# Statistics and transposes of a streaming encoder kernel written into the matmul loops beside them

## The chip, the cores and the metric

The kernel runs on the 8 cores of one Trainium2 chip. Every core computes one of the 8 batch elements with the same program; the cores exchange nothing. The metric is the device time of the slowest core in microseconds (us). The engines of a core are named as the profile names them: PE (matmul), PEld (PE's weight loads), DVE (vector), ACT (scalar, activation functions), POOL and SP (both used here to issue DMAs).

## The reference

A trunk of four layers over a residual stream h of 2048 tokens by 1024 channels. Layers 0 and 1 have a gated MLP mixer (A), layers 2 and 3 a stick-breaking attention (B) whose keys and values are computed once after layer 1.

```python
for i in range(DEPTH):                       # DEPTH = 4, N_A = 2
    hn = rmsnorm(h, norm_g[i])
    if i < N_A:
        mix = gmlp_mixer(hn, ...)            # gelu(u) * spatial(layernorm(gelu(v))) * silu(gate) @ w_out
    else:
        if k_sh is None:
            kv = rmsnorm(h, kv_norm_g) @ w_kv        # once
        q, gate = jnp.split(hn @ b_w_in[i - N_A], 2, axis=-1)
        o = stick_breaking(q, k_sh, v_sh)
        mix = (o * jax.nn.silu(gate)) @ b_w_out[i - N_A]
    h = h + mix
    h = h + jax.nn.sigmoid(h @ ple_gate_w[i]) * (p[i] @ ple_w[i])    # "PLE"
return rmsnorm(h, final_g)
```

rmsnorm needs for each token the mean square of its 1024 channels; layernorm in mixer A needs mean and variance over 2048 channels.

## The kernel before

The stream lies in SBUF as `H`, 16 tiles of 128 tokens by 1024 channels, f32. All work goes by layer and, in a layer, by half (`hf`): 8 token tiles (`ii`) each. There is no scheduler: the order in the source is the order on each engine, and a small class puts the semaphore waits between engines by named regions. An instruction that waits holds up all that is behind it on its engine.

A half of a layer goes through these stages:

- **Norm** (`phase_norm`, L402 to L422). SP loads the gain vector into `GB`, the buffer that the two `TA` tiles of the other stages also use, so this DMA waits for their last user. ACT squares the 8 tiles with a running sum (L407), DVE, ACT (a square root, L413) and DVE (L414) make 8 reciprocal norms of them, then for each tile DVE scales it into bf16 (L418, two `HN` buffers), PE transposes it in 8 pieces of 128 by 128 (L428) into a PSUM bank, and ACT copies it into `HT` (L430).
- **Mixer A**, layers 0 and 1 (`phase_A`). The V projection: for 4 column blocks `c` and 8 tiles, 8 matmuls (L468) and a Gelu on ACT (L471) into `X`. Then the layer norm statistics on DVE: for each tile 4 bn_stats (L478) and a bn_aggr (L480), a few small steps for all tiles (L481 to L485), and the spatial stage (L491 to L510). Then U and gate (L524 to L545), and the output projection WO in two column halves `dc`: for each tile 16 matmuls (L560) and a DVE addition into `H` (L564).
- **Mixer B**, layers 2 and 3 (`phase_B`). For the first head Q and gate are projected (L681), DVE moves Q out (L686), ACT takes an exponential of the gate (L691); then attention runs through all heads (Z matmuls L748, two ACT functions L761 and L763, and so on), with the projections of the next head fed in between. The output projection BO: 8 matmuls (L852) and an addition (L856) per tile and `dc`.
- **PLE** (`phase_ple`, L570 to L612). POOL issues the load of the input embedding `PT`. For each tile DVE casts `H` to bf16 (L576), PE transposes, ACT copies into `HT`. Then for two column halves and 8 tiles 8 gate matmuls (L596) and 2 matmuls of the embedding (L601), a Tanh on ACT (L605) and two DVE steps into `H` (L607, L611).
- After layer 1, **keys and values** (`phase_kv`): the same norm with another gain, K (L631) and V (L645, L648), for both halves.

The weights come in units of 512 KB through a ring of 4 slots (`RING`), 7 in mixer A (three more lie in `X`). POOL issues these DMAs in the order of use, as early as a slot is free; a unit's DMA waits on POOL's queue for the matmuls that last read its slot, and all behind it waits too. In PLE the first `dc` needs three units: two of the gate weight and `sw`, which holds the embedding's weight and is first read by L601.

PSUM has 8 banks, taken in turn (6 during attention). The final norm (L860 on) makes statistics of its own.

Of the kernel before, what the change touches and what calls it, by code (L numbers as in the profile page):

```python
# [11 lines left out]
S = 2048  # L12
# [205 lines left out]
def build(layers=(0, 1, 2, 3), final=True, dbg=False):  # L218
# [62 lines left out]
    SML = sb("SML", [128, 64], F32)  # L281
    ST = SML[:, 0:24]
# [29 lines left out]
    rST = Reg(); rMV = Reg(); rSV = Reg()  # L312
    rX = [Reg(f"X{i}") for i in range(8)]
# [88 lines left out]
    def phase_norm(goff, hf):  # L402
        sc.dma("sp", GB[:, :], vecs_d[:, goff:goff + 1024], "gb", writes=rGBL)
        for ii in range(8):
            i = hf * 8 + ii
            hb = ii % 2
            sc.op("act", lambda e: e.activation(out=HN[hb][:, :], in_=H3[:, i, :], func=AF.Square,  # L407
                                                 accum_out=SS[:, i:i + 1]),
                  reads=[rH[i]], writes=[rHN[hb], rSS])
# [4 lines left out]
        sc.op("dve", lambda e: e.reciprocal(out=RS[:, sl], in_=RS[:, sl]), reads=[rRS], writes=[rRS])  # L414
        for ii in range(8):
            i = hf * 8 + ii
            hb = ii % 2
            sc.op("dve", lambda e: e.scalar_tensor_tensor(out=HN[hb][:, :], in0=H3[:, i, :], scalar=RS[:, i:i + 1],  # L418
                                                           in1=GB[:, :], op0=ALU.mult, op1=ALU.mult),
                  reads=[rH[i], rRS] + rGBL, writes=[rHN[hb]])  # L420
            transpose_tile(HN[hb], rHN[hb], 8, lambda k: HT3[:, k, ii * 128:(ii + 1) * 128], [rHT[ii]],
                           HT3[:, :, ii * 128:(ii + 1) * 128])  # L422
# [9 lines left out]
    def phase_A(l, hf):  # L432
        if True:
# [115 lines left out]
            if l == 0 and hf == 0:  # L549
                dump("GAT", X[:, 0:16384], rX)  # L550
            for dc in range(2):
# [3 lines left out]
                for ii in range(8):  # L555
                    i = hf * 8 + ii
                    b = bank()
                    for k in range(16):
# [6 lines left out]
                          reads=[rPS[b], rH[i]], writes=[rH[i]])  # L565
        if l == 0 and hf == 0:
# [3 lines left out]
    def phase_ple(l, hf):  # L570
        sc.dma("pool", PT3[:, :, :], pT_d[l * 128:(l + 1) * 128, :].rearrange("p (k t) -> p k t", t=S)[:, :, hf * HALF:(hf + 1) * HALF],
               "pt", writes=rPTL)
        for ii in range(8):
            i = hf * 8 + ii
            hb = nxt("hn", 2)
            sc.op("dve", lambda e: e.tensor_copy(out=HN[hb][:, :], in_=H3[:, i, :]), reads=[rH[i]], writes=[rHN[hb]])  # L576
            transpose_tile(HN[hb], rHN[hb], 8, None, [rHT[ii]], HT3[:, :, ii * 128:(ii + 1) * 128])
# [3 lines left out]
        for dc in range(2):  # L581
# [9 lines left out]
            for ii in range(8):  # L591
# [8 lines left out]
                for k in range(2):  # L600
# [11 lines left out]
                      reads=[rTA[ta], rH[i]], writes=[rH[i]])  # L612

# [37 lines left out]
    def phase_B(l, hf):  # L651
        if True:
            SCALE = 1.0 / np.sqrt(128.0)

            phase_norm(VOFF[f"ng{l}"], hf)
            bank_set[0] = [0, 1, 2, 3, 6, 7]
# [185 lines left out]
            bank_set[0] = list(range(8))  # L842
            for dc in range(2):
# [3 lines left out]
                for ii in range(8):  # L847
                    i = hf * 8 + ii
                    b = bank()
                    for k in range(8):  # L850
# [6 lines left out]
                          reads=[rPS[b], rH[i]], writes=[rH[i]])  # L857
        phase_ple(l, hf)
# [61 lines left out]
```

How the kernel before makes its waits and increments, by code:

```python
    def _wait(self, eng, toks):  # L58
        best = {}
        for t in toks:
            if t is None:
                continue
            assert t.sem is not None, f"unresolved token from {t.eng} needed by {eng}"
            key = t.sem
            if key not in best or best[key].val < t.val:
                best[key] = t
        for key, t in best.items():
            if self.seen[eng].get(key, 0) >= t.val:
                continue
            self.E[eng].wait_ge(t.sem, t.val)
            self.seen[eng][key] = t.val
# [23 lines left out]
    def op(self, eng, fn, reads=(), writes=(), signal=True):  # L95
        self._wait(eng, self._deps(eng, reads, writes))
        inst = fn(self.E[eng])
        tok = Tok(eng)
        if signal:
            if self.cnt[eng] >= SEM_CHUNK:
                self._newsem(eng)
            self.cnt[eng] += 1
            inst.then_inc(self.sems[eng], 1)
            tok.sem = self.sems[eng]
            tok.val = self.cnt[eng]
            for p in self.pending[eng]:
                p.sem = tok.sem
                p.val = tok.val
            self.pending[eng] = []
        else:
            self.pending[eng].append(tok)
        self._mark(tok, reads, writes)
        return tok
# [1 line left out]
    def dma(self, q, out, in_, semname, reads=(), writes=()):  # L115
# [3 lines left out]
        ent = self.dsem[semname]  # L119
        ent[1] += 16
        self.E[q].dma_start(out=out, in_=in_).then_inc(ent[0], 16)
        tok = Tok("dma:" + semname)
```

## Time and profile before

| | before |
|---|---|
| median of 3 runs | 3742.37 us (3739.89 to 3862.1) |
| the profiled execution, its own time | 3738.83 us |
| span of its slowest core, from first to last instruction | 3737.6 us |
| spans of all 8 cores | 3723.3 to 3737.6 us |
| PE busy | 2675.5 us, 72% of the span |
| DVE busy | 1957.3 us, 52% |
| ACT busy | 1759.9 us, 47% |
| mean granted PE clock | 0.851 to 0.853 of full speed |

The profile is read in this order. The chain that ended last tells which engine the end of the program hangs on. The timeline of single stages then tells where PE stands still, for how long, and on which instruction of which engine it waits: a row gives the start, the duration, the engine, the line, the operation, output and input, how many instructions were merged, and in brackets the idle time of the engine before it with what ended it. The table of windows gives busy time and granted PE clock for a stretch. Landing times of DMAs come from the view of the tile that they write.

### The profile page before, as it was taken

The page shows a single profiled execution, that of the slowest core. Times are in us where ns is not written, and L with a number is a line of the kernel's source. Part 1 is how long each engine was busy: PE and PEld are TensorE (multiplying, and loading weights), DVE is VectorE, ACT ScalarE, POOL GpSimd, SP SyncE. Part 2 cuts the span into 40 slices and gives each one's busy share as a digit, 9 for nine tenths or more (in the row PEclk, how much of TensorE's full clock was granted, in tenths as well). Part 3 has the DMA queues.
Part 4 walks back from the last instruction along what each step waited for, and adds up shares of the span by engine and source line. Part 5 has one row for each costly group of instructions (what it writes and reads, how often), then busy time and mean ns, then how long its engine had stood idle before and what let it go on. Part 6 is the DMA issues. An engine that isn't in the chain of part 4 may idle for free.

```text
span 3737.6 us, 44708 instructions; the slowest of 8 cores (3723.3 to 3737.6 us)
## 1 busy us (share of the span) xinstructions
PE 2675.5 (72%) x12352; PEld 1188.6 (32%) x12352; DVE 1957.3 (52%) x3222; ACT 1759.9 (47%) x3164; POOL 136.7 (4%) x247
## 2 busy tenths in 40 slices
PE   1659984698648985599886676777685667677772
PEld 1224432343324442244342233222232223222230
DVE  1335324344334344353337765777756774778753
ACT  2233143322333143331435544888835553788852
POOL 0000000000000000000000000000000000000000
PEclk9759986699858987599887788999997788899996
DMA  6305431244303422053231112000021103000012
GB/s 167 45 0 74 68 57 23 51 68 70 63 1 51 68 57 45 1 77 64 55 64 18 18 30 50 12 12 7 12 40 37 20 12 62 12 12 12 12 29 101
DMA packets 43311, 157.14 MB, mean 42 GB/s; under 512 B 4672, under 2 KB 4800, under 8 KB 42560
## 3 DMA queue, kind: packets, MB, share of 16 engines
q0 software_dynamic: 36016, 126.50, 20.6%
q1 hardware_dynamic: 7056, 27.79, 2.2%
q8 instruction: 109, 1.79, 0.2%
q14 instruction: 130, 1.06, 0.1%
HBM read 272.37 MB, written 8.39 MB: 75 GB/s over the span
## 4 chain that ended last, share of the span: by engine, by line
PE 54%; DVE 18%; ACT 11%; issue 11%; DMA 2%; SPq 1%; DVEq 1%; ACTq 0%; POOLq 0%
PE ps L524 6%; PE ps L596 6%; PE ps L529 6%; PE ps L560 6%; PE ps L468 5%; PE ps L681 4%; ACT EE L761 3%; PE ps L504 3%; PE ps L507 3%; ACT LP L763 3%; PE ps L852 3%; DVE LSUM L794 3%; DVE TAA L705 3%; DVE SML L478 2%; DVE TAA L494 2%
## 5 line engine op out<-in xcount | busy, mean ns | idle before, releaser
L763 ACT ACTIVATE LP<-EE 128x512 bf16<-128x512 f32 (+3 forms) x640 | 362.0, 566 | 93.1 <-DVE LSUM L794 1.3
L794 DVE TENSOR_TENSOR LSUM<-LSUM,LP 128x512 f32<-128x512 f32 (+3 forms) x576 | 335.5, 582 | 130.8 <-ACT LP L763 111.9
L761 ACT ACTIVATE EE<-ps 128x512 f32<-128x512 f32 (+3 forms) x640 | 338.3, 529 | 110.7 <-PE ps L752 76.6
L784 ACT ACTIVATE AT<-ps 128x512 bf16<-128x512 f32 (+3 forms) x640 | 332.3, 519 | 110.9 <-PE ps L775 108.9
L504 PE MATMUL ps<-X 128*128 128x128 bf16 x512 | 147.2, 288 | 319.1 <-DVE X L496 319.1
L770 PE MATMUL ps<-LP,CST 128*128 128x512 bf16 (+3 forms) x640 | 236.6, 370 | 187.6 <-ACT LP L763 186.5
L775 PE MATMUL ps<-LSUMB,CST 128*128 128x512 bf16 (+2 forms) x576 | 223.0, 387 | 196.0 <-DVE LSUMB L797 194.3
L430 ACT COPY HT<-ps 128x1024 bf16<-128x1024 bf16 x144 | 140.3, 1028 | 428.0 <-PE ps L428 425.9
L681 PE MATMUL ps<-HT,RING 128*128 128x512 bf16 x1024 | 301.5, 415 | 0.2 <-ACT HT L430 0.2
L797 DVE CAST LSUMB<-LSUM 128x512 bf16<-128x512 f32 x576 | 245.6, 426 | 99.7 <-DVE LSUM L794 81.1
L428 PE MATMUL ps<-CST,HN 128*128 128x128 bf16 x1152 | 120.3, 269 | 220.7 <-DVE HN L418 197.7
L806 PE MATMUL ps<-AT,X 128*128 128x512 bf16 (+3 forms) x640 | 242.8, 379 | 13.4 <-ACT AT L784 12.1
L748 PE MATMUL ps<-PT,X 128*128 128x512 bf16 (+3 forms) x640 | 237.3, 371 | 20.3 <-DVE PT L686 20.1
L705 DVE RECIPROCAL TAA<-TAA 128x128 f32<-128x128 f32 x256 | 242.2, 946 | 7.5 <-DVE TAA L705 0.9
L494 DVE TENSOR_TENSOR TAA<-TAA,OGT 128x512 f32<-128x512 f32 x128 | 87.8, 686 | 253.5 <-ACT TAA L491 253.5
L539 DVE SCALAR_TENSOR_TENSOR TBB<-TAA,ps 128x512 bf16<-128x512 f32 x128 | 87.9, 687 | 233.0 <-ACT TAA L537 233.0
L596 PE MATMUL ps<-RING,HT 128*128 128x512 bf16 x800 | 196.5, 386 | 18.2 <-DMA RING<-wts 18.2
L121 POOL DMA_DIRECT2D RING<-wts x169 | 94.1, 560 | 2899.9 <-PE ps L748 1103.2
L478 DVE BATCH_NORM_STATS2 SML<-X 128x6 f32<-128x512 bf16 x128 | 88.8, 694 | 198.8 <-ACT X L471 185.9
L510 ACT CAST X<-ps 128x512 bf16<-128x512 f32 x128 | 75.0, 586 | 244.4 <-PE ps L507 244.4
L770 PEld LDWEIGHTS ps<-LP,CST 128*128 128x128 bf16 x640 | 64.5, 101 | 364.7 <-issue 352.4
L504 PEld LDWEIGHTS ps<-X 128*128 128x128 bf16 x512 | 53.7, 105 | 381.2 <-issue 325.3
(103 smaller groups left out, 4236.8 us busy)
## 6 DMA issues: line engine op xcount, KB each, us to landing
RING<-wts POOLq DMA_DIRECT2D x169, 512.0 KB, 5.8
X<-wts POOLq DMA_DIRECT2D x63, 512.0 KB, 6.7
H<-x SPq DMA_DIRECT2D x16, 512.0 KB, 32.0
y<-H SPq DMA_DIRECT2D x16, 512.0 KB, 2.6
TAA<-vecs SPq DMA_DIRECT2D x11, 512.0 KB, 8.8
OGT<-vecs SPq DMA_DIRECT2D x4, 1024.0 KB, 21.3
PT<-pT POOLq DMA_DIRECT2D x8, 512.0 KB, 13.8
X<-vecs SPq DMA_DIRECT2D x2, 512.0 KB, 17.5
```

What stands on the lines that cost most here:

```text
L504: sc.op("pe", lambda e: e.matmul(PS[b][:, jj * 128:(jj + 1) * 128], lhsT=VHAT[:, j * 128:(j + 1) * 128], rhs=WST3[:, g, :], start=True, st ...
L596: sc.op("pe", lambda e: e.matmul(PS[bg][:, :], lhsT=HT3[:, k, ii * 128:(ii + 1) * 128], rhs=slot3(s_, 4)[:, k % 4, :], start=(k == 0), sto ...
L681: sc.op("pe", lambda e: e.matmul(PS[b][:, :], lhsT=w3[:, k, co:co + 128], rhs=HT3[:, k, st * 512:(st + 1) * 512], start=(k == 0), stop=(k ...
L705: sc.op("dve", lambda e: e.reciprocal(out=TA[ta][:, sl_], in_=TA[ta][:, sl_]), reads=[rTA[ta]], writes=[rTA[ta]])
L748: sc.op("pe", lambda e: e.matmul(Z[:, cs], lhsT=KT3[:, hd, kb * 128:(kb + 1) * 128], rhs=QT[qb][:, qs], start=True, stop=not diag, skip_gr ...
L761: sc.op("act", lambda e: e.activation(out=EE[:, cs], in_=PS[zb][:, cs], func=AF.Exp), reads=[rPS[zb]], writes=[rEE])
L763: sc.op("act", lambda e: e.activation(out=LP[lb][:, cs], in_=EE[:, cs], func=AF.Ln, bias=1.0), reads=[rEE], writes=[rLP[lb]])
L770: sc.op("pe", lambda e: e.matmul(Z[:, cs], lhsT=NEGTRI, rhs=LP[lb][:, cs], start=False, stop=s["first"], skip_group_check=True), reads=[rC ...
L784: sc.op("act", lambda e: e.activation(out=AT[ab][:, cs], in_=PS[zb][:, cs], func=AF.Exp), reads=[rPS[zb]], writes=[rAT[ab]])
L794: sc.op("dve", lambda e: e.tensor_tensor(out=LSUM[:, cs], in0=LSUM[:, cs], in1=LP[lb][:, cs], op=ALU.add), reads=[rLS, rLP[lb]], writes=[rLS])
L797: sc.op("dve", lambda e: e.tensor_copy(out=LSUMB[k_][:, :], in_=LSUM[:, :]), reads=[rLS], writes=[rLSB[k_]])
L806: sc.op("pe", lambda e: e.matmul(PS[ob][:, cs], lhsT=V3[:, kb, hd * 128:(hd + 1) * 128], rhs=AT[ab][:, cs], start=s["first"], stop=s["last ...
```

## The change

There are three edits, and a string `OPT = "sp"` that turns on the first and the third ("s" and "p").

1. The statistics of the norm become a function `norm_stats(hf)`, with a flag for each half that says whether they are up to date. `phase_norm` calls it, and does nothing where the flag is set; in addition `phase_A` and `phase_B` call `norm_stats(1 - hf)`, the statistics of the other half, right behind their own `phase_norm`. `phase_ple` clears the flag of its half at its end. The squares' unused output goes to `EE` and no longer to `HN`.
2. Each bn_stats stands right behind the Gelu that wrote its 512 columns, in the loop over `c`, and writes to a tile `ST8` with room for all 8 tiles; the 8 bn_aggr stay behind the loop.
3. The cast and the transposes of PLE (`ple_prep_tile`) stand in the second `dc` of the WO and BO loops, right behind the addition of the tile. The load of `PT` stands ahead of the WO or BO loop.

The diff, cut to its core:

```diff
+    JUNK = EE[:, :].bitcast(BF16)
+    stats_ready = [False, False]
+    def norm_stats(hf):
+        if stats_ready[hf]:
+            return
         for ii in range(8):
             i = hf * 8 + ii
-            hb = ii % 2
-            sc.op("act", lambda e: e.activation(out=HN[hb][:, :], in_=H3[:, i, :], func=AF.Square,
-                                                 accum_out=SS[:, i:i + 1]),
-                  reads=[rH[i]], writes=[rHN[hb], rSS])
+            sc.op("act", lambda e: e.activation(out=JUNK, in_=H3[:, i, :], func=AF.Square, accum_out=SS[:, i:i + 1]),
+                  reads=[rH[i]], writes=[rEE, rSS])
...
+        stats_ready[hf] = True
+    def phase_norm(goff, hf):
+        sc.dma("sp", GB[:, :], vecs_d[:, goff:goff + 1024], "gb", writes=rGBL)
+        norm_stats(hf)
...
+    def ple_prep_tile(hf, ii):
+        i = hf * 8 + ii
+        hb = nxt("hn", 2)
+        sc.op("dve", lambda e: e.tensor_copy(out=HN[hb][:, :], in_=H3[:, i, :]), reads=[rH[i]], writes=[rHN[hb]])
+        transpose_tile(HN[hb], rHN[hb], 8, None, [rHT[ii]], HT3[:, :, ii * 128:(ii + 1) * 128])
...
             phase_norm(VOFF[f"ng{l}"], hf)
+            if "s" in OPT:
+                norm_stats(1 - hf)
...
                     sc.op("act", lambda e: e.activation(out=X3[:, ii, c * 512:(c + 1) * 512], in_=PS[b][:, :], func=AF.Gelu),
                           reads=[rPS[b]], writes=[rX[ii]])
+                    sc.op("dve", lambda e: e.bn_stats(out=ST8[:, ii * 24 + c * 6:ii * 24 + (c + 1) * 6],
+                                                       in_=X3[:, ii, c * 512:(c + 1) * 512]),
+                          reads=[rX[ii]], writes=[rST8[ii]])
...
             for ii in range(8):
-                for q in range(4):
-                    sc.op("dve", lambda e: e.bn_stats(out=ST[:, q * 6:(q + 1) * 6], in_=X3[:, ii, q * 512:(q + 1) * 512]),
-                          reads=[rX[ii]], writes=[rST])
-                sc.op("dve", lambda e: e.bn_aggr(out=MV8[:, ii * 2:(ii + 1) * 2], in_=ST), reads=[rST], writes=[rMV])
+                sc.op("dve", lambda e: e.bn_aggr(out=MV8[:, ii * 2:(ii + 1) * 2], in_=ST8[:, ii * 24:(ii + 1) * 24]),
+                      reads=[rST8[ii]], writes=[rMV])
...
+            ple_load_pt(l, hf)
             for dc in range(2):
...
                     sc.op("dve", lambda e: e.tensor_tensor(out=hv, in0=hv, in1=PS[b][:, :], op=ALU.add),
                           reads=[rPS[b], rH[i]], writes=[rH[i]])
+                    if dc == 1 and "p" in OPT:
+                        ple_prep_tile(hf, ii)
...
     def phase_ple(l, hf):
-        sc.dma("pool", PT3[:, :, :], pT_d[l * 128:(l + 1) * 128, :].rearrange("p (k t) -> p k t", t=S)[:, :, hf * HALF:(hf + 1) * HALF],
-               "pt", writes=rPTL)
-        for ii in range(8):
-            i = hf * 8 + ii
-            hb = nxt("hn", 2)
-            sc.op("dve", lambda e: e.tensor_copy(out=HN[hb][:, :], in_=H3[:, i, :]), reads=[rH[i]], writes=[rHN[hb]])
-            transpose_tile(HN[hb], rHN[hb], 8, None, [rHT[ii]], HT3[:, :, ii * 128:(ii + 1) * 128])
+        if "p" not in OPT:
+            for ii in range(8):
+                ple_prep_tile(hf, ii)
...
+        stats_ready[hf] = False
```

What stands where now, first on PE in the first half of layer 0, from the end of WO's first column half through its second to the start of PLE. `X` and `RING` are the ring's slots or the mixer's values, `ps` a PSUM bank. Before (L560 is WO, L428 a transpose, L596 PLE's gate):

```order
L560 MATMUL ps<-X 128x512 x12
L560 MATMUL ps<-RING,X 128x512 x128
L428 MATMUL ps<-CST,HN 128x128 x64
L596 MATMUL ps<-X,HT 128x512 x8
L601 MATMUL ps<-X,PT 128x512 x2
```

Changed, the last two tiles and the start of PLE (L583 is WO, L447 a transpose, L617 PLE's gate):

```order
L583 MATMUL ps<-RING,X 128x512 x16
L447 MATMUL ps<-CST,HN 128x128 x8
L583 MATMUL ps<-RING,X 128x512 x16
L447 MATMUL ps<-CST,HN 128x128 x8
L617 MATMUL ps<-X,HT 128x512 x8
L622 MATMUL ps<-X,PT 128x512 x2
```

The 64 transposes that stood in one block behind the 128 matmuls stand in 8 blocks of 8, one behind each tile's 16 matmuls. The same holds for BO, with 8 matmuls a tile.

Second, on ACT from the end of the first half of layer 2 into the second half's attention. Before (L430 copies transposes into `HT`, L605 is PLE's Tanh, L407 the squares, L413 the square root, L691 the gate's exponential, L761 the first function of attention):

```order
L430 COPY HT<-ps 128x8x128 x8
L605 ACTIVATE TAA<-ps 128x512 x16
L407 ACTIVATE HN,SS<-H 128x1024 x8
L413 ACTIVATE RS<-RS 128x8
L430 COPY HT<-ps 128x8x128 x8
L691 ACTIVATE TAA<-ps 128x512 x2
L761 ACTIVATE EE<-ps 128x128
```

Changed (L449 the copies, L626 the Tanh, L413 the squares, L418 the square root, L715 the exponential, L785 attention):

```order
L449 COPY HT<-ps 128x8x128 x8
L626 ACTIVATE TAA<-ps 128x512 x16
L449 COPY HT<-ps 128x8x128 x8
L413 ACTIVATE EE,SS<-H 128x1024 x8
L418 ACTIVATE RS<-RS 128x8
L715 ACTIVATE TAA<-ps 128x512 x2
L785 ACTIVATE EE<-ps 128x128
```

The squares and the square root went from ahead of the norm's 8 copies to behind them, ahead of the gate's exponential; they are now those of the other half.

Third, on DVE in the first half of layer 0, at the end of the V projection's statistics. Before, the last tile's:

```order
L478 BN_STATS SML<-X 128x6 x4
L480 BN_AGGR SML<-SML 128x2
L481 TENSOR_SCALAR SML<-SML 128x8
L484 RECIPROCAL SML<-SML 128x8
L485 SCALAR_TENSOR_TENSOR SML<-SML 128x8
```

Changed, from the norm's scaling on (L428 is the scaling, L416 and L419 are the two DVE steps of the other half's statistics):

```order
L428 SCALAR_TENSOR_TENSOR HN<-H,RS,TAA 128x1024 x8
L416 TENSOR_SCALAR RS<-SS 128x8
L419 RECIPROCAL RS<-RS 128x8
L494 BN_STATS ST<-X 128x6 x32
L501 BN_AGGR SML<-ST 128x2 x8
L503 TENSOR_SCALAR SML<-SML 128x8
L506 RECIPROCAL SML<-SML 128x8
L507 SCALAR_TENSOR_TENSOR SML<-SML 128x8
```

The 32 bn_stats, each of which now waits only for its own Gelu, stand ahead of the 8 bn_aggr, and the two steps of the other half's statistics stand ahead of them all. With the flags the statistics are computed nine times instead of ten: twice at the start of layer 0, not at all in the first half of layer 2 (they are those of the key and value stage), and once more than needed in the second half of layer 3. They stand behind the norm and ahead of attention in three halves: the second of layer 2 and both of layer 3.

## Rows read from the trace of the kernel before

**Rows 1.** The page, the chain of work that ended last, shares by engine

```profile
PE 54%; DVE 18%; ACT 11%; issue 11%; DMA 2%; SPq 1%; DVEq 1%; ACTq 0%; POOLq 0%
```

**Rows 2.** Timeline, layer 0, first half: V projection into the spatial stage

```profile
128.09 3.08 DVE L478 BATCH_NORM_STATS2 SML<-X 128x6 f32<-128x512 bf16 x4 [45.72 <-ACT X L471]
...
139.47 0.60 ACT L471 ACTIVATE X<-ps 128x512 bf16<-128x512 f32 x1 [1.13 <-PE ps L468]
...
156.15 0.26 DVE L480 BATCH_NORM_AGGREGATE SML<-SML 128x2 f32<-128x24 f32 x1
156.51 0.17 DVE L481 TENSOR_SCALAR SML<-SML 128x8 f32<-128x8 f32 x1
...
165.99 0.27 PE L504 MATMUL ps<-X 128*128 128x128 bf16 x1 [26.66 <-DVE X L496]
```

**Rows 3.** The chain in order of time (start, us, what): one WO column half

```profile
388.09 27.64 PE ps L560 x128
```

**Rows 4.** Timeline, layer 0, first half: end of WO, start of PLE

```profile
449.55 0.69 DVE L564 TENSOR_TENSOR H<-H,ps 128x512 f32<-128x512 f32 x1 [2.77 <-PE ps L560]
...
450.98 1.22 PE L428 MATMUL ps<-CST,HN 128*128 128x128 bf16 x16 [1.61 <-DVE HN L576]
...
455.64 1.22 PE L428 MATMUL ps<-CST,HN 128*128 128x128 bf16 x16 [0.34 <-DVE HN L576]
...
456.69 1.89 PE L596 MATMUL ps<-X,HT 128*128 128x512 bf16 x8
```

**Rows 5.** Timeline, layer 2, first half: end of BO, start of PLE

```profile
2239.89 1.66 POOL L121 DMA_DIRECT2D RING<-wts  x2 [12.07 <-PE ps L852]
...
2240.96 1.22 PE L428 MATMUL ps<-CST,HN 128*128 128x128 bf16 x16 [1.61 <-DVE HN L576]
...
2246.67 1.89 PE L596 MATMUL ps<-RING,HT 128*128 128x512 bf16 x8
```

**Rows 6.** Landing of the two RING loads of rows 5 (tile RING, 2239 to 2242)

```profile
DMA to landing us min/median/max: 5.6/6.3/7.1
```

**Rows 7.** Timeline, layer 0, second half: the norm's first scaling

```profile
506.08 2.48 DVE L418 SCALAR_TENSOR_TENSOR HN<-H,RS,TAA 128x1024 bf16<-128x1024 f32 x2 [2.50 <-DMA TAA<-vecs]
```

**Rows 8.** Timeline, keys and values, first half: the gain's DMA, the first scaling

```profile
1797.29 21.19 SPq L121 DMA_DIRECT2D TAA<-vecs  x2
...
1807.62 2.48 DVE L418 SCALAR_TENSOR_TENSOR HN<-H,RS,TAA 128x1024 bf16<-128x1024 f32 x2 [0.18 <-DVE RS L414]
```

**Rows 9.** Landing of the gain loads from 1785 to 1825 (tile TAA)

```profile
DMA to landing us min/median/max: 4.4/4.5/4.7
```

**Rows 10.** Timeline, layer 2, second half: squares, square root, gain's DMA, first scaling

```profile
2287.72 1.05 ACT L407 ACTIVATE HN<-H 128x1024 bf16<-128x1024 f32 x1
...
2289.56 0.33 SPq L121 DMA_DIRECT2D TAA<-vecs  x1
...
2299.19 0.21 ACT L413 ACTIVATE RS<-RS 128x8 f32<-128x8 f32 x1
...
2299.88 2.48 DVE L418 SCALAR_TENSOR_TENSOR HN<-H,RS,TAA 128x1024 bf16<-128x1024 f32 x2 [0.18 <-DVE RS L414]
```

**Rows 11.** Landing of the gain load of rows 10 (tile TAA, 2285 to 2315)

```profile
DMA to landing us min/median/max: 9.0/9.0/9.0
```

**Rows 12.** Timeline, layer 2, second half: end of the norm, start of attention

```profile
2310.49 2.10 ACT L430 COPY HT<-ps 128x1024 bf16<-128x1024 bf16 x2 [0.55 <-PE ps L428]
...
2311.65 7.91 PE L681 MATMUL ps<-HT,RING 128*128 128x512 bf16 x32 [0.16 <-ACT HT L430]
...
2318.03 1.28 ACT L691 ACT_TABLE_LOAD   x1 [5.43 <-PE ps L681]
2319.32 1.09 ACT L691 ACTIVATE TAA<-ps 128x512 f32<-128x512 f32 x2
2320.29 0.28 ACT L761 ACTIVATE EE<-ps 128x128 f32<-128x128 f32 x1
```

**Rows 13.** Windows: length, busy us (count) PE PEld DVE ACT POOL, PEclk, DMA, GB/s

```profile
166.00:275.00 109.00, 55.73 (x253) 26.05 (x253) 36.84 (x56) 39.44 (x59) 0.00 (x0) 0.50 0.00 1
...
2400.00:2500.00 100.00, 72.42 (x303) 27.47 (x304) 79.03 (x145) 86.75 (x175) 1.06 (x2) 0.97 0.07 12
```

**Rows 14.** Timeline, PE: inside attention at 2206, and PLE after a late weight unit

```profile
2206.41 0.38 PE L770 MATMUL ps<-LP,CST 128*128 128x512 bf16 x1 [0.67 <-ACT LP L763]
...
2208.16 0.38 PE L770 MATMUL ps<-LP,CST 128*128 128x512 bf16 x1 [0.67 <-ACT LP L763]
...
2269.51 1.86 PE L596 MATMUL ps<-RING,HT 128*128 128x512 bf16 x4 [4.55 <-DMA RING<-wts]
```

More of the change, by code:

```diff
@@ L1 @@
 import numpy as np
+OPT = "sp"
 from contextlib import ExitStack
@@ L281, in build @@
     SML = sb("SML", [128, 64], F32)
+    ST8 = sb("ST8", [128, 192], F32)
     ST = SML[:, 0:24]
@@ L312, in build @@
     rST = Reg(); rMV = Reg(); rSV = Reg()
+    rST8 = [Reg() for _ in range(8)]
     rX = [Reg(f"X{i}") for i in range(8)]
@@ L400, in build @@
         sc.dma("sp", H3[:, i, :], x_d[i * 128:(i + 1) * 128, :], f"x{i}", writes=[rH[i]])
-    def phase_norm(goff, hf):
-        sc.dma("sp", GB[:, :], vecs_d[:, goff:goff + 1024], "gb", writes=rGBL)
+    JUNK = EE[:, :].bitcast(BF16)
[3 more added lines that the diff above has]
+            return
         for ii in range(8):
             i = hf * 8 + ii
-            hb = ii % 2
-            sc.op("act", lambda e: e.activation(out=HN[hb][:, :], in_=H3[:, i, :], func=AF.Square,
-                                                 accum_out=SS[:, i:i + 1]),
-                  reads=[rH[i]], writes=[rHN[hb], rSS])
+            sc.op("act", lambda e: e.activation(out=JUNK, in_=H3[:, i, :], func=AF.Square, accum_out=SS[:, i:i + 1]),
+                  reads=[rH[i]], writes=[rEE, rSS])
         sl = slice(hf * 8, hf * 8 + 8)
@@ L420, in phase_norm, with ple_load_pt @@
                   reads=[rH[i], rRS] + rGBL, writes=[rHN[hb]])
-            transpose_tile(HN[hb], rHN[hb], 8, lambda k: HT3[:, k, ii * 128:(ii + 1) * 128], [rHT[ii]],
-                           HT3[:, :, ii * 128:(ii + 1) * 128])
+            transpose_tile(HN[hb], rHN[hb], 8, None, [rHT[ii]], HT3[:, :, ii * 128:(ii + 1) * 128])
[3 more added lines that the diff above has]
+        sc.op("dve", lambda e: e.tensor_copy(out=HN[hb][:, :], in_=H3[:, i, :]), reads=[rH[i]], writes=[rHN[hb]])
+        transpose_tile(HN[hb], rHN[hb], 8, None, [rHT[ii]], HT3[:, :, ii * 128:(ii + 1) * 128])
+    def ple_load_pt(l, hf):
+        sc.dma("pool", PT3[:, :, :], pT_d[l * 128:(l + 1) * 128, :].rearrange("p (k t) -> p k t", t=S)[:, :, hf * HALF:(hf + 1) * HALF],
+               "pt", writes=rPTL)
     def transpose_tile(src, rsrc, nk, dst_fn, wregs, dst_all):
@@ L655, in phase_B @@
             phase_norm(VOFF[f"ng{l}"], hf)
+            if "s" in OPT:
+                norm_stats(1 - hf)
             bank_set[0] = [0, 1, 2, 3, 6, 7]
@@ L842, in phase_B @@
             bank_set[0] = list(range(8))
+            ple_load_pt(l, hf)
             for dc in range(2):
@@ L857, in phase_B @@
                           reads=[rPS[b], rH[i]], writes=[rH[i]])
+                    if dc == 1 and "p" in OPT:
+                        ple_prep_tile(hf, ii)
         phase_ple(l, hf)
```

## The prediction

> **What bounds the kernel now.** I read the chain that ended last first: a little over half of it is PE, less than a fifth DVE [rows 1]. So the end hangs on PE's work and on the places where PE stands still for another engine. The changed instructions lie at three such places, and for each I read the timeline of its stage.
>
> The largest gap is behind the V projection of mixer A. The last Gelu ends at 139.47 + 0.60 = 140.07, but PE starts the spatial stage only at 165.99, after 26.66 us of idling [rows 2]. DVE is the cause. It sat idle for 45.72 us through the first three column blocks; then each tile costs four bn_stats (3.08, so 0.77 each) and a bn_aggr (0.36 from its start to the next instruction's), which is twice the pace of PE's tiles (8 matmuls of 27.64 / 128 = 0.216, 1.73 us) [rows 2, 3]. So DVE is done only at 156.51.
>
> The second gap is between WO or BO and PLE. PE ends WO at 450.98 - 1.61 = 449.37 and starts PLE at 456.69, 7.32 us later, with all 64 transposes in between [rows 4]. BO shows the same: 2239.35 to 2246.67 [rows 5].
>
> The third is the norm. Its first scaling waits for the square roots or for the gain's DMA, whichever is later. In the second half of layer 0 the DMA came last [rows 7], in the second half of layer 2 the statistics, but not by much: the DMA, issued at 2289.56 and landed 9.0 us later, was there at 2298.56, and scaling began at 2299.88 [rows 10, 11].
>
> **The change part by part, bn_stats.** Each bn_stats now follows its own Gelu, and 0.77 fits into the 1.73 us of a tile. Behind the last Gelu there remain one bn_stats and 8 bn_aggr: 140.07 + 0.1 + 0.77 + 8 x 0.36 = 143.8, where it was 156.51 (L481) [rows 2]. The bounds are narrow: an aggr lasts 0.26, so 142.9 to 143.8. Nothing else that the spatial stage waits for is late, as DVE alone held it. This is 12.8 us in each of four halves: **-51**.
>
> **PLE's transposes.** PE executes in order, and the transposes of a tile now stand between its matmuls and those of the next tile. They need the tile's addition and cast, which need the matmuls' end. The trace of before shows exactly this chain once per half: 1.61 us from the end of the last matmul to the first transpose, through addition and cast [rows 4], and the same 1.61 behind BO [rows 5]. Before, it was paid once, and the later casts ran beside the transposes (0.34 of waiting per pair of tiles). Now it is paid for all 8 tiles, with nothing behind it on PE that could run, since the next tile's matmuls are queued behind the transposes. A tile adds: the last matmul's drain, 1.89 - 8 x 0.216 = 0.16 (otherwise covered by the next matmul); the wait, 1.61; 8 transposes, half of 456.69 - 455.64 = 1.05, so 0.53 [rows 3, 4]. That is 2.30, for 8 tiles 18.4, against 0.16 + 7.32 = 7.5 before. So a half loses 10.9 us, in mixer A and in B alike, as the length of the matmul group does not enter. Eight halves: **+87**. As every piece is a row, I bound it by 80 and 92 only.
>
> What the removed block covered is late next. In mixer B the ring has 4 slots, and `sw`, which L601 needs, is loaded only when BO's last matmul has freed a slot: issued at 2239.89, landed 5.6 us later at the earliest, so 6.1 us behind BO's end at 2239.35 [rows 5, 6]. Before, L601 was reached 7.32 + 1.73 us behind that end, so the load was hidden. Now only the last tile's wait and transposes (1.61 + 0.53) and 8 gate matmuls (1.73) lie between, 3.9 us: a wait of 2.3 in each of four halves, **+9**. If `sw` is the second of the two loads it is some 5 us each, if it comes sooner, nothing. In mixer A the ring has 7 slots and `sw` is loaded a column half earlier. The earlier load of `PT` has its buffer free behind the last Z matmul in B, and its time before was hidden; I cost it at nothing.
>
> PE's clock could make this stage dearer. PE would now stop for 1.61 us behind each 3.46 us (WO) or 1.73 us (BO) of matmuls. In attention PE stops for 0.67 us every 1.75 us, and the granted clock there is 0.97 [rows 13, 14]; the stop of 1.61 behind WO left the transposes and PLE at the 2.4 GHz level (8 matmuls in 1.89) [rows 4]; after a stop of 4.55 four matmuls took as long, 1.86, which is the 1.2 GHz level [rows 14]. In the spatial stage, where PE works half of the time in long blocks, the clock is 0.50 throughout [rows 13]. So stops of 1.61 are nearer to the first two, and I take the full clock. The Trainium skill speaks against this: "TensorE: Matmul & The Clock Gate", section "A second HAM failure mode: psum-queue depth-cycling", says that frequent short idles between groups of matmuls make the clock swing between its two levels. Attention's rows do not bear that out here; what it would cost is the first rival.
>
> **The norm's statistics.** Taken out of the norm, they leave the gain's DMA as the last arrival, and its issue does not move, since it waits for the last user of its buffer. Layer 0's second half gains nothing [rows 7]. The key and value stage gains 1807.62 - (1797.29 + 4.5) = 5.8, as its DMA is quick [rows 8, 9]. For the five others with statistics ahead (both halves of layers 1 and 3, the second of layer 2) I take 1.3 each from the one shown [rows 10, 11]. The start, the second key and value half and layer 2's first half gain next to nothing, having theirs beside other work or still in place. Sum -12.
>
> Their new place has a price in mixer B. The block from the first square to the square root's end is 2299.19 + 0.21 - 2287.72 = 11.7 us of ACT [rows 10]. It now starts when the copies end, at 2312.59, and ends at 2324.3; but ACT's next work, the table load for the gate's exponential, began at 2318.03, and attention's first ACT step follows it directly [rows 12]. DVE is held as well: its two steps wait for the squares, and Q's move to SBUF is queued behind them. So attention starts 6.2 us later in three halves, **+19**. In mixer A the same block delays the first Gelu to 0.94 + 11.7 + 1.28 + 0.60 = 14.5 us behind PE's start; PE fills 8 banks meanwhile (8 x 1.73 = 13.8), so I cost it at nothing, at most 0.7 each. The norm part together: **+6**.
>
> **Sum.** -51 + 87 + 9 + 6 = +51 or 52, against the profiled execution's own 3738.83: 3791 us, 1.3% over the median of 3742.37, which is 3.5 above that execution. The bounds: +16 (transposes 80, `sw` and attention's delay free) to +76, so 3755 to 3815. Two per cent, about what a measurement of this kernel can tell from no change, lie at 3667 and 3817.
>
> **The rivals.**
>
> *The clock falls* (slower). If the new stops put PE on the lower clock, a column half's 64 or 128 matmuls take twice their time. In BO alone (its share of work is the smaller) that is 13.8 us in four halves: 3791 + 55 = 3846. In WO too, 27.6 us in four more halves: 3957. For it speaks the spatial stage at 0.50, against it attention at 0.97 [rows 13]. It decides from one stop on that is long enough to lower the clock, and 1.61 was not, once. Chances 0.09 and 0.05.
>
> *The transposes' wait is hidden* (below my forecast). If PE found work during the 1.61 us, the 8 x 8 waits with their drains, 113 us, would go: 3678. Against it: in-order queue, shown by the order of PE's rows. Chance 0.03.
>
> *The bn_stats do not get ahead* (the change does not do what it says). DVE is held by the other half's statistics for some 14 us at the start of each V projection; if the backlog lasted to the end, the 51 would be lost: 3842. Against it: 8 waiting bn_stats are 6 us of work, with 55 us of stage to come. Chance 0.03.
>
> **How the numbers follow.** My forecast has 0.80, with its own range of 3755 to 3815. The rivals at 3842 and 3846 have 0.12 together and lie within the range if it reaches to 3860; 3678 and 3957 (0.08) stay out, and with some error of my own inside the forecast the range of 3755 to 3860 holds about 8 in 10. Slower by over 2% are the first and the last rival (0.17) and the upper end of the forecast (0.05): 0.22. Faster by over 2% would need the hidden wait and more: 0.03. The rest, 0.75, is within 2%.
>
> **What would show it.** In the profile of the changed kernel: PE's idle time ahead of the spatial stage near 14 instead of 26.66; in WO's and BO's second column half a wait of about 1.6 on the cast's `HN` ahead of each block of 8 transposes; a wait of PE for a RING load at L601's successor at the start of PLE in layers 2 and 3; the first scaling of nearly every norm released by the gain's DMA; and attention's first exponential some 6 us later behind its norm in three halves. If the windows over WO's and BO's second half show a granted clock well below 1, the first rival holds. I would be wrong altogether if the waits at the transposes were shorter than the addition and the cast that they depend on.

## The result

The changed kernel is slower. Its median over ten runs is 3801.65 us. The ratio of its time to the kernel before, on the same chips, is 1.017, with a 95% interval of 1.0139 to 1.0201. Some executions of either kernel ran with one die at a lower clock; the ratio leaves them out. The profiled execution took 3801.26 us, 62.4 more than that of the kernel before (3738.83), with a span of 3800.2 us.

So the size was close (3791, inside the range of 3755 to 3860), but "within 2%" was the wrong thing to expect of the measurement: 1.7% is more than five times the half width of its interval, and it is a loss. The 52 us of the forecast were 62 to 63. This is where they lie, from the first PE row of one stage to the first PE row of the next in the two timelines:

| stretch | halves | forecast | measured |
|---|---|---|---|
| V projection to the spatial stage (layers 0, 1) | 4 | -51 | -50.6 |
| WO to PLE (layers 0, 1) | 4 | +44 | +53.9 |
| BO to PLE (layers 2, 3) | 4 | +44 | +46.3 |
| PLE to the next norm's first transpose (layers 0, 1) | 4 | -8 | -11.3 |
| PLE to the next norm's first transpose or the end (layers 2, 3) | 4 | +5 | +4.2 |
| norm's first transpose to BO, halves with moved statistics | 3 | +19 | +20.7 |
| all else | | 0 | -0.5 |
| sum | | +52 | +62.7 |

The chain that ended last has the same shape as in [rows 1], with more of it in waits for a DMA (the page, shares by engine):

```profile
PE 53%; DVE 17%; issue 12%; ACT 11%; DMA 4%; SPq 1%; DVEq 1%; ACTq 0%; POOLq 0%
```

**The V projection's end**, the answer to [rows 2] (timeline):

```profile
139.80 0.60 ACT L492 ACTIVATE X<-ps 128x512 bf16<-128x512 f32 x1 [1.13 <-PE ps L489]
140.57 0.69 DVE L494 BATCH_NORM_STATS2 ST<-X 128x6 f32<-128x512 bf16 x1 [1.03 <-ACT X L492]
141.18 2.81 DVE L501 BATCH_NORM_AGGREGATE SML<-ST 128x2 f32<-128x24 f32 x8
144.10 0.17 DVE L503 TENSOR_SCALAR SML<-SML 128x8 f32<-128x8 f32 x1
...
153.57 0.27 PE L526 MATMUL ps<-X 128*128 128x128 bf16 x1 [13.98 <-DVE X L518]
```

The last bn_stats starts 0.17 behind the last Gelu, the eight aggregates take 2.81, and PE's gap is 13.98 where it was 26.66.

**WO's second column half**, the answer to [rows 4] (timeline, layer 0, first half, one tile and the last):

```profile
427.39 0.69 DVE L587 TENSOR_TENSOR H<-H,ps 128x512 f32<-128x512 f32 x1 [4.31 <-PE ps L583]
428.18 0.69 DVE L436 CAST HN<-H 128x1024 bf16<-128x1024 f32 x1
429.02 0.61 PE L447 MATMUL ps<-CST,HN 128*128 128x128 bf16 x8 [1.74 <-DVE HN L436]
429.46 3.62 PE L583 MATMUL ps<-RING,X 128*128 128x512 bf16 x16
...
458.45 0.61 PE L447 MATMUL ps<-CST,HN 128*128 128x128 bf16 x8 [1.85 <-DVE HN L436]
458.90 1.89 PE L617 MATMUL ps<-X,HT 128*128 128x512 bf16 x8
```

PE stops ahead of every block of transposes, as the forecast said, but for 1.74 to 1.85 and not for 1.61. The reason can be read here: the cast starts 0.79 behind the addition's start, at 428.18. In the kernel before the first cast started 0.60 behind the start of the addition of [rows 4], 449.55 (timeline, before):

```profile
450.15 1.30 DVE L576 CAST HN<-H 128x1024 bf16<-128x1024 f32 x2
```

**The start of PLE in layer 2**, the answer to [rows 5]: the weight unit that the block used to hide is waited for (timeline, PE and POOL):

```profile
2248.14 1.17 POOL L122 DMA_DIRECT2D RING<-wts  x2 [29.57 <-PE ps L877]
2249.44 0.61 PE L447 MATMUL ps<-CST,HN 128*128 128x128 bf16 x8 [1.85 <-DVE HN L436]
2249.89 1.89 PE L617 MATMUL ps<-RING,HT 128*128 128x512 bf16 x8
2253.55 0.59 PE L622 MATMUL ps<-RING,PT 128*128 128x512 bf16 x2 [1.78 <-DMA RING<-wts]
```

**All of PE's waits for these** (the view of waits: engine, line, what was waited for, us in total, times, longest):

```profile
PE ps L526 <- DVE X L518: 267.3, 32, 14.0
...
PE ps L447 <- DVE HN L436: 115.9, 64, 2.2
PE ps L772 <- DVE PT L710: 39.8, 31, 7.4
...
PE ps L622 <- DMA RING<-wts: 6.9, 4, 1.8
```

The 64 waits ahead of PLE's transposes take 115.9 us, 1.81 each.

**The norm and the start of attention in layer 2, second half**, the answers to [rows 10, 12] (timeline):

```profile
2304.92 2.48 DVE L428 SCALAR_TENSOR_TENSOR HN<-H,RS,TAA 128x1024 bf16<-128x1024 f32 x2 [8.88 <-DMA TAA<-vecs]
...
2306.46 2.10 PE L447 MATMUL ps<-CST,HN 128*128 128x128 bf16 x16 [12.39 <-DVE HN L428]
...
2317.61 1.06 ACT L413 ACTIVATE EE<-H 128x1024 bf16<-128x1024 f32 x1
...
2327.62 0.17 DVE L416 TENSOR_SCALAR RS<-SS 128x8 f32<-128x8 f32 x1 [12.22 <-ACT EE L413]
2327.87 1.28 ACT L418 ACT_TABLE_LOAD   x1 [0.42 <-DVE RS L416]
...
2329.65 1.49 DVE L710 TENSOR_SCALAR PT<-ps 128x512 bf16<-128x512 f32 x2
2330.69 1.09 ACT L715 ACTIVATE TAA<-ps 128x512 f32<-128x512 f32 x2
2331.28 0.26 PE L772 MATMUL ps<-PT,X 128*128 128x128 bf16 x1 [6.84 <-DVE PT L710]
```

The first scaling is released by the gain's DMA and by nothing else. The squares start behind the copies, DVE stands 12.22 us behind them with Q's move (L710) queued, PE waits 6.84 us for Q, and the gate's exponential (L715) is 24.2 us behind the norm's first transpose (2306.46), where it was 17.9 (2319.32 in [rows 12], behind a first transpose at 2301.42).

**PE's clock** (windows: length, busy us (count) PE PEld DVE ACT POOL, PEclk, DMA, GB/s; WO's second column half in the four halves of layers 0 and 1, then BO's in layer 2):

```profile
402.90:458.90 56.00, 36.17 (x194) 16.54 (x193) 11.74 (x17) 7.08 (x7) 3.87 (x8) 0.91 0.24 38
836.60:894.05 57.45, 38.02 (x194) 16.91 (x192) 11.74 (x17) 7.08 (x7) 3.95 (x8) 0.88 0.21 38
1272.70:1328.00 55.30, 36.94 (x194) 16.89 (x193) 11.74 (x17) 7.08 (x7) 3.88 (x8) 0.91 0.22 39
1705.90:1757.35 51.45, 33.88 (x194) 16.04 (x192) 11.74 (x17) 7.08 (x7) 3.87 (x8) 0.97 0.22 42
2216.80:2249.90 33.10, 18.68 (x130) 9.31 (x129) 11.74 (x17) 7.08 (x7) 2.22 (x4) 1.00 0.19 33
```

In BO the granted clock is full, in WO it is 0.88 to 0.97. The first of these column halves, cut into three, shows where it is lost (timeline, then windows):

```profile
411.09 1.86 PE L583 MATMUL ps<-RING,X 128*128 128x512 bf16 x4 [5.41 <-DMA RING<-wts]
```

```profile
402.90:410.00 7.10, 2.78 (x13) 1.07 (x11) 0.69 (x1) 0.00 (x0) 2.11 (x4) 1.00 0.55 80
410.00:420.20 10.20, 7.30 (x23) 2.93 (x24) 1.38 (x2) 1.01 (x1) 0.00 (x0) 0.50 0.93 150
420.20:458.90 38.70, 26.09 (x159) 12.54 (x158) 9.68 (x14) 6.07 (x6) 1.75 (x4) 1.00 0.00 1
```

PE stopped for 5.41 us for a late weight unit, until 411.09. The clock fell to 0.50, the 1.2 GHz level, at the end of that stop, and from 420.20 on it was full again, while PE went on stopping ahead of every block of transposes.

### The profile page after: what moved, and what is told of

The parts are those of the page before. It is cut to its first block, busy times and chain, and to the rows that moved or that the text cites. A ratio compares the mean times of both kernels' runs of the same rounds, so it can differ in the third digit from the quotient of the medians.

```text
span 3800.2 us, 44749 instructions; the slowest of 8 cores (3780.8 to 3800.2 us)
## 1 busy us (share of the span) xinstructions
PE 2691.4 (71%) x12352; PEld 1187.7 (31%) x12352; DVE 1957.5 (52%) x3220; ACT 1754.8 (46%) x3147; POOL 131.2 (3%) x247
## 4 chain that ended last, share of the span: by engine, by line
PE 53%; DVE 17%; issue 12%; ACT 11%; DMA 4%; SPq 1%; DVEq 1%; ACTq 0%; POOLq 0%
PE ps L546 6%; PE ps L583 6%; PE ps L551 6%; PE ps L617 6%; PE ps L489 5%; PE ps L705 4%; ACT EE L785 3%; PE ps L526 3%; PE ps L529 3%; PE ps L877 3%; DVE LSUM L818 3%; ACT LP L787 3%; DVE TAA L729 3%; DVE TAA L516 2%; PE ps L447 2%
## 5 line engine op out<-in xcount | busy, mean ns | idle before, releaser
L449 ACT COPY HT<-ps 128x1024 bf16<-128x1024 bf16 x144 | 145.7, 1012 | 607.4 <-PE ps L447 605.2
L785 ACT ACTIVATE EE<-ps 128x512 f32<-128x512 f32 (+3 forms) x640 | 338.3, 529 | 117.2 <-PE ps L776 82.3
L447 PE MATMUL ps<-CST,HN 128*128 128x128 bf16 x1152 | 120.6, 268 | 299.5 <-DVE HN L428 181.4
L830 PE MATMUL ps<-AT,X 128*128 128x512 bf16 (+3 forms) x640 | 243.4, 380 | 12.6 <-ACT AT L808 11.3
L617 PE MATMUL ps<-RING,HT 128*128 128x512 bf16 x800 | 197.9, 388 | 18.0 <-DMA RING<-wts 18.0
L447 PEld LDWEIGHTS ps<-CST,HN 128*128 128x128 bf16 x1152 | 92.1, 120 | 350.7 <-issue 350.7
L626 ACT ACTIVATE TAA<-ps 128x512 f32<-128x512 f32 x128 | 76.4, 597 | 219.7 <-PE ps L617 210.4
```

The source lines that it names most:

```text
L447: sc.op("pe", lambda e: e.transpose(out=pv[:, k, :], in_=src[:, k * 128:(k + 1) * 128], identity=IDENT), reads=[rsrc, rCST], writes=[rPS[b ...
L617: sc.op("pe", lambda e: e.matmul(PS[bg][:, :], lhsT=HT3[:, k, ii * 128:(ii + 1) * 128], rhs=slot3(s_, 4)[:, k % 4, :], start=(k == 0), sto ...
L785: sc.op("act", lambda e: e.activation(out=EE[:, cs], in_=PS[zb][:, cs], func=AF.Exp), reads=[rPS[zb]], writes=[rEE])
L830: sc.op("pe", lambda e: e.matmul(PS[ob][:, cs], lhsT=V3[:, kb, hd * 128:(hd + 1) * 128], rhs=AT[ab][:, cs], start=s["first"], stop=s["last ...
```

## The experiments

All of them were timed beside the kernel before. Times are the profiled execution's own unless more are given; a ratio is that to the kernel before, with its 95% interval. The first four are the parts of the change, and one way to mend its dearest part.

### The bn_stats edit alone

```diff
-OPT = "sp"
+OPT = ""
```

> The bn_stats edit (and the earlier PT load) without the moved statistics and transposes. Theory (the three edits act on three separate stretches, so they add): the stretch from the first V matmul to the first spatial matmul is 12 to 14 us shorter in each of four halves, as in the changed kernel, and nothing else moves: 3739 - 51 = 3688 us. Rival (part of that gain is only there because the norm's statistics were moved as well): the four stretches shorten by clearly less, 3700 us or more.

Measured: 3684.20 us, ratio 0.9851 (0.9832 to 0.9871). The first stretch, from the first V matmul to the first spatial matmul, is 71.4 us in layer 0's first half (82.7 before), and 70.9, 69.9 and 70.6 in the others (84.2, 83.6, 83.4), together -51.1 on this core, whose trace lacks some matmul records, and -50.4 on core 5, complete in both runs. The earlier load of `PT` and the squares' output in `EE` stay in this kernel. The edit is independent of the others and by far the largest gain in the change.

### With the moved statistics

```diff
-OPT = "sp"
+OPT = "s"
```

> bn_stats and the moved statistics, transposes where they were. Theory: against the bn_stats edit alone the ends of PLE in layers 0 and 1 gain some 11 us together and those in layers 2 and 3 some 4, while attention starts 6 to 7 us later in three halves: 3688 - 15 + 20 = 3693 us, with the first attention exponential some 25 us behind the norm's first transpose instead of 19. Rival (the statistics are a gain and the later attention start is absorbed further on): 3673 us.

Measured: 3694.99 us, ratio 0.9875 (0.9856 to 0.9895): 10.5 us dearer by the medians of the runs in the ratios (3694.99 against 3684.5), though the two intervals overlap. The stretches show both sides. From the norm's first transpose to BO it is 4.7, 5.8 and 8.2 us longer than with bn_stats alone in the three halves (430.33, 267.64 and 432.40 against 425.68, 261.87 and 424.20), +18.6. The norms give back less than that. The moved statistics are a loss in layers 2 and 3.

### With the moved transposes

```diff
-OPT = "sp"
+OPT = "p"
```

> bn_stats and the moved transposes, statistics where they were. Theory (a wait of 1.8 us ahead of every block of 8 transposes, because the cast needs the addition of its own tile to have ended): against the bn_stats edit alone +12.5 us in each of eight halves and some 7 us of waiting for the weight unit that the PLE block used to hide: 3688 + 107 = 3795 us. Rival (the excess over the forecast is PE's clock falling in WO, not the wait): waits of 1.6 and WO windows well below the 0.96 that they had before, and BO halves no dearer than the forecast 10.9: about 3780 us.

Measured: 3793.40 us in the profiled run, a single time without an interval, 109 above the bn_stats edit alone. The waits ahead of the transposes and for the weight unit (waits of PE):

```profile
PE ps L447 <- DVE HN L436: 116.3, 64, 2.2
...
PE ps L622 <- DMA RING<-wts: 6.8, 4, 1.8
```

1.82 us a wait, as the theory had it. BO to PLE takes 46.9 us in each half where it took 35.1 to 36.0, so BO too is dearer than the forecast's 10.9 although its clock stays full: the excess there is the wait. In WO a part comes from the clock (0.88 to 0.94 in this run). So neither theory holds alone in WO.

### Transposes one tile later

```diff
...
-                    if dc == 1 and "p" in OPT:
-                        ple_prep_tile(hf, ii)
+                    if dc == 1 and "p" in OPT:
+                        pend.append((ii, ple_cast(hf, ii)))
+                        if ii >= 1:
+                            ple_tr(*pend.pop(0))
...
+                if pend:                          # in PLE, behind a tile's gate matmuls
+                    ple_tr(*pend.pop(0))
```

`ple_cast` and `ple_tr` are the two halves of `ple_prep_tile`.

> As the last one, but the transposes of a tile stand behind the matmuls of the next tile, and those of the last tile behind PLE's first 8 gate matmuls, so that no cast is waited for. Theory (the loss is the wait alone, not the interleaving): a half costs 8 x 0.53 instead of the 7.5 of the block before, -26 in eight halves, and the weight unit is waited for some 3 us in four: 3688 - 26 + 12 = 3674 us, with WO's clock near 0.96. Rival (interleaved transposes cost PE something of their own, its clock or its pace): above 3700 us although no transposes wait.

Measured: 3673.19 us, ratio 0.9816 (0.9792 to 0.9839). No transposes of PLE wait any more, and a tile of WO takes 3.90 us (3.456 of matmuls and 0.44 of transposes). The price is at the weight unit, now 3.2 us each (waits of PE):

```profile
PE ps L637 <- DMA RING<-wts: 12.7, 4, 3.2
```

The same transposes at nearly the same place cost 120 us less, so the loss is the wait and not the interleaving. The clock's half of the expectation missed: WO's column halves still show 0.91 to 0.95, with the stop for the late unit in them.

### Cast and transposes behind the next tile's addition

```diff
-                    if dc == 1 and "p" in OPT:
-                        ple_prep_tile(hf, ii)
+                    if dc == 1 and "p" in OPT and ii >= 1:
+                        ple_prep_tile(hf, ii - 1)
+                        if ii == 7:
+                            ple_prep_tile(hf, ii)
```

> bn_stats and the moved transposes, but cast and transposes of a tile stand behind the next tile's addition, so that the cast no longer needs the addition that is ahead of it. Theory (of the 1.8 us of each wait 0.2 are the cast's wait for the end of its own tile's addition): the waits ahead of the transposes are 1.6 us, seven in a half instead of eight, and the half costs 3 us less: 3793 - 25 = 3768 us. Rival (the whole 1.8 is the way from PE through DVE back to PE, whatever the cast reads): seven waits of 1.8, about 3781 us.

Measured: 3757.96 to 3761.98 us in five runs (the profiled run is the upper end), 3792.14 and 3797.68 in two more that the ratio takes in, 1.0058 (1.001 to 1.0105). The waits and one tile (waits of PE, then the timeline):

```profile
PE ps L447 <- DVE HN L436: 90.3, 56, 2.0
```

```profile
429.07 0.69 DVE L587 TENSOR_TENSOR H<-H,ps 128x512 f32<-128x512 f32 x1 [4.31 <-PE ps L583]
429.68 0.69 DVE L436 CAST HN<-H 128x1024 bf16<-128x1024 f32 x1
430.51 0.61 PE L447 MATMUL ps<-CST,HN 128*128 128x128 bf16 x8 [1.54 <-DVE HN L436]
```

1.61 us a wait: the cast starts 0.61 behind the addition's start when it doesn't read what the addition writes. This settles the 0.2 us. By the five runs the kernel is some 8 us faster than expected: BO's halves save 3.3 us each, as reckoned, WO's 6.1, and there the clock is 0.97 in all four on this core and 0.93 to 1.00 over the cores whose records are complete (0.88 to 0.94 with the waits of 1.8).

### The statistics ahead of BO

```diff
             phase_norm(VOFF[f"ng{l}"], hf)           # in phase_B
-            if "s" in OPT:
-                norm_stats(1 - hf)
...
             ple_load_pt(l, hf)                       # ahead of BO
+            if "s" in OPT:
+                norm_stats(1 - hf)
```

with `OPT = "s"`.

> bn_stats and moved statistics, transposes where they were; in layers 2 and 3 the other half's statistics stand ahead of BO, where ACT is idle, and not behind the norm. Theory (the moved statistics gain some 15 us at the norms and lose some 20 only by standing ahead of attention): attention starts 19 us behind the norm's first transpose again, and the time is 3688 - 15 = 3673 us. Rival (the later attention start has another cause, or the squares hold up PLE instead): 3685 us or more.

Measured: 3674.22 us in the profiled run, 3677.42 and 3720.63 in two more, ratio 0.9874 (0.9772 to 0.9976), so the time alone does not tell it from the statistics' first place; the stretches do. From the norm's first transpose to BO it takes 424.31, 260.81 and 425.49 us in the three halves, as in the kernel before (424.08, 262.64, 424.40). The gate's exponential is 17.5 us behind the norm's first transpose again (timeline, layer 2, second half):

```profile
2238.88 2.10 PE L447 MATMUL ps<-CST,HN 128*128 128x128 bf16 x16 [12.20 <-DVE HN L428]
...
2256.33 0.60 ACT L713 ACTIVATE TAA<-ps 128x512 f32<-128x512 f32 x1 [6.22 <-PE ps L703]
```

So the later start of attention came from the place of the statistics alone. In the kernel before ACT had 5.43 us to spare where the change put them [rows 12], for 11.7 us of work, and stood idle for 30.46 through BO (timeline, before):

```profile
2241.66 7.43 ACT L430 COPY HT<-ps 128x1024 bf16<-128x1024 bf16 x8 [30.46 <-PE ps L428]
```

### All three, mended

The edits of "Transposes one tile later" and "The statistics ahead of BO" together, with `OPT = "sp"`.

> All three edits, with the transposes one tile behind and the statistics ahead of BO. Theory (the parts add): 3673 - 15 = 3658 us, faster than the kernel before by 2.2%. Rival (the parts share a gain): 3665 us or more.

Measured: 3661.24 us in the profiled run, median 3659.13, ratio 0.9767 (0.9727 to 0.9808). The parts add, as expected.

### Five slots in the ring

```diff
-NSLOT = 4
+NSLOT = 5
...
-    AT = [sb(f"AT{i}", [128, NQ], BF16) for i in range(2)]
+    AT = [HN[i][:, 0:NQ] for i in range(2)]
...
-    rLP = [Reg(), Reg(), Reg()]; rAT = [Reg(), Reg()]
+    rLP = [Reg(), Reg(), Reg()]; rAT = rHN
```

on top of the last one.

> As the last one, with a ring of five slots instead of four (eight in mixer A); the room is made by letting attention's AT buffers share the norm's HN buffers. Theory (the waits for weight units, 13 us at the start of PLE, 18 at its second column half and some 20 at WO's second column half, come from the ring's size): all three go, 3658 - 50 = 3608 us. Rival (the loads are late for another reason, or the earlier loads only move the wait): the waits shorten by less than half, 3635 us or more.

Measured: 3604.37 and 3608.01 us, 3635.07 in the profiled run, ratio 0.9651 (0.9584 to 0.9718), the fastest version. The three waits for weight units, 17.5 + 19.3 + 13.3 us in the version before it, are gone from the view of waits.

### The waits of 1.8 without a late unit

`OPT = "p"` as above, with the ring's edit.

> bn_stats and the moved transposes with their waits, statistics where they were, and a ring of five slots, so that WO's second column half has no late weight unit. It asks what lowers PE's clock in that column half (0.88 to 0.94 with the waits, 0.96 before). Theory (the stop of some 5 us for the late unit lowers it, and the 1.8 us stops only keep it from coming back or lower it again when they come after a low stretch): with no late unit the four column halves stay at 1.00 as BO's do, and the time is 3793 - 44 for the three waits for units - 10 for the clock = 3739 us. Rival (the 1.8 us stops lower the clock in WO by themselves): the four column halves are clearly below 1.00 although nothing waits for a unit, 3750 us or more.

Measured: 3731.68 to 3735.06 us in seven runs, 3745.81 in the profiled one, ratio 0.9958 (0.9916 to 1.0001), 60 below the same kernel with four slots. The clock in WO's second column halves (windows, layers 0 and 1, on the slowest core, core 5):

```profile
419.00:469.70 50.70, 35.78 (x193) 16.60 (x192) 11.74 (x17) 7.08 (x7) 3.82 (x8) 0.93 0.27 42
848.40:895.60 47.20, 32.44 (x193) 15.52 (x192) 11.74 (x17) 7.08 (x7) 4.20 (x8) 1.00 0.26 45
1275.30:1322.20 46.90, 32.37 (x192) 15.46 (x191) 11.85 (x17) 7.08 (x7) 3.78 (x7) 1.00 0.27 45
1701.70:1748.50 46.80, 32.38 (x193) 15.42 (x192) 11.75 (x17) 7.08 (x7) 3.28 (x6) 1.00 0.26 45
```

```profile
PE ps L447 <- DVE HN L436: 116.9, 64, 2.2
```

The waits are the same (1.83 each), nothing waits for a unit, and three of the four column halves keep the full clock. The other cores put the first one in its place: on six of the eight all four column halves have 1.00, as here on core 1 (windows, the first column half):

```profile
403.00:450.40 47.40, 32.48 (x194) 15.54 (x193) 11.74 (x17) 7.08 (x7) 3.91 (x8) 1.00 0.27 46
```

Only cores 4 and 5 lost it, and only in that half, where their V projection too ran at 0.79 (0.92 on core 1) and took 11 us longer. So the stops of 1.8 us alone did lower the clock, but in 2 of 32 column halves, and the time is near that of the theory.

### The transposes in one block, with five slots

The fastest version with `OPT = "s"` and the transposes where they stood before the change.

> The fastest version so far, but with the transposes in one block ahead of PLE as in the kernel before (bn_stats moved, statistics ahead of BO, ring of five slots). Theory (the transposes one tile behind are worth 8 x 3.2 us, and their price at the weight units is gone with five slots): 3606 + 26 = 3632 us, with PE standing still some 7 us between WO or BO and PLE and no wait for a unit. Rival (once the units are no longer late the block costs nothing that the other order does not pay elsewhere): within 8 us of 3606.

Measured: 3635.12 and 3638.84 us, ratio 0.9724 (0.9704 to 0.9743). The transposes one tile later are worth some 30 us, four a half, once the units are not late. Beside the kernel with the waits of 1.8 and five slots, this one also shows what a half pays at the full clock: on core 1 WO to PLE takes 62.8 to 63.8 us here and 74.5 to 75.0 there, BO to PLE 35.2 here and 47.0 in three halves there, so 11 to 12 in both, whatever the length of the matmul groups.

## Why the prediction was right or wrong, point by point

**bn_stats, -51.** Right: -50.6 in the change and -50.4 to -51.1 alone, by the step that was forecast (one bn_stats and eight aggregates behind the last Gelu; DVE was the only holder).

**PLE's transposes, +87.** The mechanism was right: one stop ahead of each block, eight in a half, nothing to cover it, and the same for WO and BO. The term was too small: with BO's and WO's halves together it is +100, and the sum missed nowhere else by as much. The step that failed is "exactly this chain once per half: 1.61 us from the end of the last matmul to the first transpose, through addition and cast". The row was read correctly, but it is not the same chain that the change repeats. There the first cast was that of tile 0, whose addition had long ended; it was only queued behind the last addition and overlapped its end. In the changed kernel the cast reads what the addition ahead of it writes, and starts 0.2 us later. 64 waits of 1.81 in place of 1.61 are 12.9 us. The cast behind the next tile's addition brought back 1.61 and shows it. That 12.9 is also the difference between 87 and 100 is luck, as two more pieces were off and nearly cancel. The 8 transposes of a tile take 0.44 to 0.45 up to the next matmul (458.45 to 458.90 in the rows above) and not 0.53, which gives back some 5 us; with both, BO's halves come to the 11.8 that three of them measured. The other piece is WO's clock (below): its halves together are 7.6 us dearer than BO's. "As every piece is a row, I bound it by 80 and 92 only" was too sure: each piece was a row, but not each dependence. The upper bound of the sum, +76, has no full working either: its pieces (transposes 92, `sw` 5 in four halves, at most 0.7 for four first Gelus) come to some +70.

**The weight unit, +9.** Right in kind and place, 6.9 measured (1.7 each for 2.3), partly because the longer waits gave the load more time. Five slots take it away.

**The clock.** "So stops of 1.61 are nearer to the first two, and I take the full clock" held for BO (1.00). In WO the step failed in part: the column half has 0.88 to 0.97 where it had 0.96 before. What the sum left out is the late weight unit at the start of that column half: the clock falls at the end of the stop for it, as the three windows above show. Over the cores with complete records the mean clock of WO's second column half, in kernels with the late unit, is 0.92 with the waits of 1.8 (in the change and with the moved transposes alone), and 0.94 to 0.96 without waits (before, with bn_stats alone, one tile later) and with the waits of 1.6. So the waits of 1.8 go with a larger loss behind the unit; why those of 1.6 do not stays open. The larger loss goes with the 7.6 us by which WO's halves are dearer than BO's (53.9 and 46.3 against the kernel before), with a late unit that came some 2 us sooner in sum (17.0 us of waiting after, 18.9 before). Without the late unit WO and BO pay the same, 11 to 12 a half, and the loss is gone but for two cores in one half. The Trainium skill's rule that frequent short idles between groups of matmuls make the clock swing ("TensorE: Matmul & The Clock Gate", "A second HAM failure mode: psum-queue depth-cycling") thus does not show in BO, and in WO without the late unit in 2 of 32 column halves only. The first rival, with whole column halves at half the clock, did not occur.

**The norm's statistics, +6.** Right: the gain's DMA is now the last arrival, the norms behind PLE in layers 0 and 1 gain 11.3 (8 forecast; layer 0's second half gained 3.1 where nothing was expected, because its gain load took 9.4 us and no longer 12.5), and attention starts 6.3 us later (6.2). Over the three halves the stretch with attention grew by 20.7 (19), of which the later start is 18.9. That the part's sum came out within 1 us is luck in its sizes, not in its mechanism: the norms gained 3 us more in layers 0 and 1 and some 1 less in layers 2 and 3 than forecast, and attention lost 2 more. The two versions with the statistics ahead of BO show that their place made them a loss.

**The rivals.** None of the others occurred. The bn_stats got ahead, and no wait of the transposes was hidden.

**The measure.** "Two per cent, about what a measurement of this kernel can tell from no change" failed too: the ratio's interval is 0.3% to either side, and the text gave 0.75 to "within 2%". The time is within 2% and still a clear loss. With a forecast of 1.3% the chance of a loss should have stood beside the chance of less than 2%.

## What to carry to other kernels

Work moved into a matmul loop is free only if what it waits for is ready when PE reaches it: here transposes directly behind the matmuls whose result they need cost 100 us, and one tile later they cost less than the block they replaced. Where a duration is taken from a trace for a chain in a new place, see that the dependences are the same too, not only the instructions. Before statistics are moved off one path, see which queue they join: ACT had 5.4 us to spare for 11.7 us of work where they were put, and stood idle for 30 us at the next stage.

## What the runs showed of the hardware

Two DVE instructions in a row, the second of which does not read the first's result, started 0.60 to 0.61 us apart although the first lasts 0.69 in the records; with a dependence and its wait it was 0.79.

PE's granted clock after short stops depended on more than their length. With stops of 1.8 us BO stayed at 1.00 in all runs that had them. WO, with twice as many matmuls between the stops, had 0.88 to 0.97 where a stop of 3 to 6 us for a late weight unit stood at its beginning, and in the column half looked at closely all of the loss began with that stop. Without that unit WO had 1.00 as well, in 30 of 32 column halves of the eight cores; the two others had 0.93 and 0.97. With stops of 1.6 us and the late unit it had 0.97 in all four on the slowest core and 0.93 to 1.00 over the cores. Why two cores lost the clock without a late unit stays open; a run that puts one stop of 5 us into BO was not made.
